# A decoder layer on eight cores: where the late weight chunks are kept, when they are loaded, and which engine makes their low halves

## The edit

The output projection's four chunks no longer share high-half buffers of the ring; the places of all later chunks are dealt anew. SyncE issues the chunks in another order (the output projection's first), and `C_GATE + 2` and `C_GATE + 3` are issued at the beginning of the expert stage, when the query of head 0 and of head 1 is done, not after the last row; they are split in the last head, between slots. The load of `g_ple` follows them, with a semaphore of its own. VectorE makes every low half; GpSimd's list `ON_POOL` (seven chunks) goes away. The high half of `C_WQ + 1` is made ahead of the expert stage.

```diff
--- before.py
+++ after.py
@@ -111,14 +111,16 @@
         return ("L", n % W_RING), ("H", n % W_RING)
 
     t, own_span = [("T", i) for i in PREFIX], ("T", OTHER)
+    low, high = [("L", i) for i in range(W_RING)], [("H", i) for i in range(W_RING)]
     places = {n: ring(n) for n in range(C_R + 1)}
     places[C_R + 1] = t[0], t[1]
-    out = ((t[2], ("H", 2)), (("M", 0), ("H", 0)), (("M", 1), ("H", 1)), (("M", 2), ("M", 3)))
-    raw = (t[3], t[4], t[5], ("L", 2), ("L", 0), own_span, ("L", 1), t[0])
-    gate = ((("H", 0), t[5]), (("H", 1), ("L", 0)), (("H", 2), own_span), (t[3], ("L", 1)))
-    places.update({C_OUT + i: at for i, at in enumerate(out)})
-    places.update({C_WQ + h: (raw[h], t[4] if h in range(2, PH, 2) else t[1]) for h in range(PH)})
-    places[C_PLE] = t[2], ("L", 2)
+    places.update({C_OUT + i: at for i, at in enumerate(((t[2], t[3]), (t[4], t[5]), (("M", 0), ("M", 1)), (low[2], ("M", 2))))})
+
+    raw = (low[0], own_span, high[2], high[0], low[1], t[0], t[2], t[3])
+    rounded = (high[1], t[1])
+    places.update({C_WQ + h: (raw[h], rounded[h % 2]) for h in range(PH)})
+    places[C_PLE] = t[4], high[2]
+    gate = ((t[5], high[0]), (low[2], low[1]), (low[0], t[0]), (own_span, high[1]))
     places.update({C_GATE + i: at for i, at in enumerate(gate)})
     return places
 
@@ -128,8 +130,6 @@
 
 
 
-
-    ON_POOL = (C_OUT, C_OUT + 1, C_OUT + 2, C_OUT + 3, C_WQ, C_WQ + 1, C_GATE + 2)
 
     def __init__(self, nc, sem, rings, src):
 
@@ -137,7 +137,7 @@
         self.places = chunk_places()
         before = {("T", t) for t in PREFIX}
         self.landed = {p: sem(f"w_landed_{p[0]}{p[1]}") for p in sorted(before | {raw for raw, _ in self.places.values()})}
-        self.hi_done, self.lo_done, self.lo_done_pool = sem("w_hi_done"), sem("w_lo_done"), sem("w_lo_done_pool")
+        self.hi_done, self.lo_done = sem("w_hi_done"), sem("w_lo_done")
 
         self.used = {}
 
@@ -185,14 +185,13 @@
         self.wait_free(act, n, self.places[n][1])
         self.nc.scalar.activation(self.part(n, 0), self.raw(n), ACT.Copy).then_inc(self.hi_done, 1)
 
-    def lo(self, eng, n):
-        eng.wait_ge(self.hi_done, n)
-        ops, done = (self.nc.gpsimd, self.lo_done_pool) if n in self.ON_POOL else (self.nc.vector, self.lo_done)
-        ops.tensor_tensor(self.part(n, 1), self.raw(n), self.part(n, 0).bitcast(F32), ALU.subtract).then_inc(done, 1)
+    def lo(self, dve, n):
+        dve.wait_ge(self.hi_done, n)
+        self.nc.vector.tensor_tensor(self.part(n, 1), self.raw(n), self.part(n, 0).bitcast(F32), ALU.subtract)\
+            .then_inc(self.lo_done, 1)
 
     def wait_lo(self, pe, n):
-        alike = [m for m in range(1, n + 1) if (m in self.ON_POOL) == (n in self.ON_POOL)]
-        pe.wait_ge(self.lo_done_pool if n in self.ON_POOL else self.lo_done, len(alike))
+        pe.wait_ge(self.lo_done, n)
 
 
 def inverse_root(nc, steps, v, y, t, half):
@@ -433,12 +432,12 @@
             W.load(sp, C_GV + 1)
             for t in PREFIX[:KT_TILES - 2]:
                 load_x_before(t, m["unit_done"], units.index((C_VB + 1, t)) + 1)
-            for n in (C_R, C_R + 1, C_OUT, C_OUT + 1, *range(C_WQ, C_WQ + 4), C_OUT + 2, C_OUT + 3):
+            for n in (*range(C_R, C_OUT + 4), C_WQ + 2, C_WQ, C_WQ + 1, C_WQ + 3, C_WQ + 4):
                 W.load(sp, n)
 
             sp.wait_ge(*W.left["T", OWN])
             sp.dma_start(keys, a["keysT"]).then_inc(s["keys_in"], 16)
-            for n in range(C_WQ + 4, C_GATE + 2):
+            for n in range(C_WQ + 5, C_GATE + 2):
                 W.load(sp, n)
 
         def gpsimd(pool):
@@ -482,8 +481,6 @@
                 pool.wait_ge(m["xb_hi"], i + 1)
                 G.tensor_tensor(x_before[t][1], x_before_raw[t], x_before[t][0].bitcast(F32), ALU.subtract)\
                     .then_inc(m["xb_lo"], 1)
-            for n in W.ON_POOL[:-2]:
-                W.lo(pool, n)
 
         def scalar(act):
             A = nc.scalar.activation
@@ -622,7 +619,7 @@
                     square_heads()
                     cat_hi(0)
                 if u == ATT + 2 * AH + 1:
-                    W.hi(act, C_OUT + 2)
+                    W.hi(act, C_OUT + 3)
                 if units[u][0] == "kx":
                     kx_part(u - KX)
                 else:
@@ -641,18 +638,20 @@
                     W.hi(act, C_R)
                 if u == KX + KD:
                     W.hi(act, C_R + 1)
+                if u == KX + KD + 1:
+                    W.hi(act, C_OUT)
                 if u == KX + KD + 2:
-                    W.hi(act, C_OUT)
+                    W.hi(act, C_OUT + 1)
                 if u == KX + KD + 3:
-                    W.hi(act, C_OUT + 1)
 
                     A(o_t[:, 0:1], gT[:, 0:1], ACT.Silu)
+                    W.hi(act, C_OUT + 2)
 
             act.wait_ge(m["unit_copied"], plain[-1])
             A(opened, opened, ACT.Silu).then_inc(m["opened"], 1)
-            W.hi(act, C_OUT + 3)
+            W.hi(act, C_WQ)
             cat_hi(1)
-            W.hi(act, C_WQ)
+            W.hi(act, C_WQ + 1)
             for c in range(NC_):
                 act.wait_ge(m["x_turned"], c + 1)
                 A(hT[0][:, 2 * c:2 * c + 2, :], columns(x_turned(ps, c)), ACT.Copy).then_inc(m["hT_hi"], 1)
@@ -876,14 +875,20 @@
                     copy_state()
                 if u == KX + KD + 2:
                     W.lo(dve, C_R + 1)
+                if u == KX + KD + 3:
+                    W.lo(dve, C_OUT)
                 if u == ATT + 2 * AH:
                     output(AH - 1)
+                    W.lo(dve, C_OUT + 1)
+            W.lo(dve, C_OUT + 2)
             cat_lo(0)
             heads_roots()
             dve.wait_ge(m["opened"], 1)
             steps(TT(opened, opened, g_gla, ALU.mult))
             open_heads()
+            W.lo(dve, C_OUT + 3)
             cat_lo(1)
+            W.lo(dve, C_WQ)
             dve.wait_ge(m["peer_in"], 16)
 
             def lo_of_hT(c):
@@ -896,6 +901,8 @@
                 dve.wait_ge(m["out_done"], c + 1)
                 cols = slice(c * CW, (c + 1) * CW)
                 TT(xg[:, cols], ps[:, OUT_BANKS[c], 0:CW], g_peer[:, cols], ALU.mult).then_inc(m["x_scaled"], 1)
+                if c == 1:
+                    W.lo(dve, C_WQ + 1)
                 if c >= 2:
                     lo_of_hT(c - 2)
             lo_of_hT(NC_ - 2)
@@ -1270,11 +1277,11 @@
 
         AHEAD = 0
 
-        SPLIT = {(PH - 3, 13): C_PLE, (PH - 2, 4): C_GATE, (PH - 2, 12): C_GATE + 1}
+        SPLIT = {(PH - 3, 13): C_PLE, (PH - 2, 4): C_GATE, (PH - 2, 12): C_GATE + 1, (PH - 1, 4): C_GATE + 2, (PH - 1, 8): C_GATE + 3}
 
         HALF = TOPK // 2
 
-        names = ("q_copied q_turned g_in final_in iota x_scaled turned hT_hi hT_lo summed rstd dve q_done qr_ready s_done "
+        names = ("q_copied q_turned g_in g_ple_in final_in iota x_scaled turned hT_hi hT_lo summed rstd dve q_done qr_ready s_done "
                  "s_ready dots_done geled weighed diag_ready rows_used half_used expert_ready gate_ready over_ready exped "
                  "p_hi p_lo e_done e_ready x2_ready gate_done opened x3_ready out_ready stored").split()
         m = {n: sem(f"x_{n}") for n in names}
@@ -1287,12 +1294,10 @@
             for done in s["mix_done"]:
                 sp.wait_ge(*done)
             sp.dma_start(embed[:, 0:KP * P], a["pT"]).then_inc(m["g_in"], 16)
-
-            sp.wait_ge(row_in[(LAST - 1) % RING], 16 * ((LAST - 1) // RING + 1))
-            sp.dma_start(g_ple[:], a["g_ple"].partition_broadcast(P)).then_inc(m["g_in"], 16)
-            sp.wait_ge(row_in[LAST % RING], 16 * (LAST // RING + 1))
             for n in range(C_GATE + 2, C_END):
                 W.load(sp, n)
+            sp.dma_start(g_ple[:], a["g_ple"].partition_broadcast(P)).then_inc(m["g_ple_in"], 16)
+            sp.wait_ge(row_in[LAST % RING], 16 * (LAST // RING + 1))
             sp.dma_start(g_final[:], a["g_final"].partition_broadcast(P)).then_inc(m["final_in"], 16)
             for half in range(2):
                 cols = slice(half * BANK, (half + 1) * BANK)
@@ -1307,7 +1312,6 @@
             nc.gpsimd.iota(iota_i[:], pattern=[[1, TOPK]], base=0, channel_multiplier=0).then_inc(m["iota"], 1)
             pool.wait_ge(m["iota"], 1)
             nc.gpsimd.tensor_copy(iota[:], iota_i[:]).then_inc(m["iota"], 1)
-            W.lo(pool, C_WQ + 1)
             for i in range(SLOTS):
                 if i % HALF == 0:
                     pool.wait_ge(m["expert_ready"], i // HALF + 1)
@@ -1317,7 +1321,6 @@
                 nc.gpsimd.indirect_dma_start(rows[i % RING][:], None, a["experts"],
                                              bass.IndirectOffsetOnAxis(ap=expert[:, i:i + 1], axis=0))\
                     .then_inc(row_in[i % RING], 16)
-            W.lo(pool, C_GATE + 2)
 
         def scalar(act):
             A = nc.scalar.activation
@@ -1360,7 +1363,6 @@
 
             query(0)
             score(0)
-            W.hi(act, C_WQ + 1)
             softmax(0)
```

(6 more changed lines are left out.)

## What the kernel has to compute

```python
for i in range(DEPTH):                      # DEPTH is 1
    h = rms_norm(x, g_mix[i])
    proj = h @ w_in[i]                      # weight chunks 0 to 11
    ...                                     # gated linear attention, dilated attention
    x = x + jnp.concatenate([oa, ob], axis=-1) @ w_out[i]      # chunks C_OUT, 12 to 15
    x = x + peer(rms_norm(x, g_peer[i]), w_peer_q[i], peer_sub_keys[i], peer_u[i], peer_v[i])
    gate = jax.nn.sigmoid(rms_norm(x, g_ple[i]) @ w_ple_gate[i])   # chunks C_GATE, 25 to 28
    x = x + (p[i] @ w_ple_proj[i]) * gate                      # chunk C_PLE, 24
return rms_norm(x, g_final)

def peer(h, w_q, sub_keys, u_table, v_table):
    qr = (hf @ w_q).reshape(t, PEER_HEADS, 2, PEER_HALF)       # chunks C_WQ, 16 to 23, one for each head
    ...                                     # top 16 of 16 x 16 key pairs: 8 x 16 = 128 experts a token
    gates = jax.nn.softmax(best, axis=-1)
    ub = jnp.take(u_table, ib, axis=0)
    a = jnp.einsum('td,thkd->thk', xb, ub)
    act = jax.nn.gelu(a, approximate=False) * gb
    vb = jnp.take(v_table, ib, axis=0)
    return jnp.einsum('thk,thkd->td', act, vb)
```

## The kernel as it stood

| | |
|---|---|
| time, median of 3 runs | 698.81 us (697.92 to 699.62) |
| profiled execution, slowest core (core 2) | 700.4 us |
| spans of the 8 cores | 684.5 to 700.4 us |
| PE busy | 541.4 us (77%) |
| DVE busy | 411.3 us (59%) |
| ACT busy | 295.7 us (42%) |
| POOL busy | 247.2 us (35%) |
| gather queue | 134.23 MB, 57.0% of the DMA engines' time |
| SyncE's queue | 43.94 MB, 20.2% |
| first gather issued, core 2 | 264.76 us |
| last row landed, core 2 | 671.78 us |

### One profiled run, no edit

How to read it: one execution, slowest core, us unless ns; L and a number is a source line. 1 busy time by engine, 2 the same in 40 slices (tenths; PEclk the granted TensorE clock), 3 DMA queues, 4 the chain that set the end, 5 groups by cost and what they waited for, 6 DMA issues and landing times.

```text
span 700.4 us, 7079 instructions; the slowest of 8 cores (684.5 to 700.4 us)
## 1 busy us (share of the span) xinstructions
PE 541.4 (77%) x2420; PEld 356.7 (51%) x2420; DVE 411.3 (59%) x872; ACT 295.7 (42%) x633; POOL 247.2 (35%) x176
## 2 busy tenths in 40 slices
PE   3898989999999856776775875975866857867565
PEld 3897889988889743332331432422422422422145
DVE  3957468543533466755746747647638647653357
ACT  5730645243225443344353533534434443543343
POOL 2997032032005823423333333432533335334211
PEclk9999999699999985899999998998999989989988
DMA  8842253141069876999999999999999999999980
GB/s 226 292 129 59 73 163 98 61 121 61 1 205 321 271 234 224 322 327 345 333 337 337 324 344 342 333 334 318 341 335 332 342 326 330 331 346 327 342 286 30
DMA packets 33206, 178.62 MB, mean 255 GB/s; under 512 B 3713, under 2 KB 10258, under 8 KB 13074
## 3 DMA queue, kind: packets, MB, share of 16 engines
q0 software_dynamic: 18432, 134.23, 57.0%
q1 hardware_dynamic: 14738, 43.94, 20.2%
HBM read 177.24 MB, written 0.52 MB: 254 GB/s over the span
## 4 chain that ended last, share of the span: by engine, by line
PE 39%; DMA 36%; DVE 14%; ACT 6%; issue 3%; POOL 0%; SPq 0%; DVEq 0%; ACTq 0%
DMA x_rows<-in_experts,x_expert 32%; PE ps L1593 10%; PE ps L916 8%; DVE x_rows L1488 4%; PE ps L925 4%; PE ps L1110 2%; PE ps L1643 2%; DMA big_raw<-in_xT 2%; PE ps L1098 2%; PE ps L1206 1%; DMA m_late_raw<-in_w_chunks 1%; PE ps L1064 1%; PE ps L1076 1%; ACT x_diag L1359 1%; DVE big L191 1%
## 5 line engine op out<-in xcount | busy, mean ns | idle before, releaser
L1593 PE MATMUL ps<-x_rows,x_diag 128*128 128x512 f32 x508 | 267.2, 655 | 109.8 <-ACT x_diag L1359 109.4
L1488 DVE CUSTOM_DVE_ANT_0 x_rows<-x_rows,xg 128x1024 f32<-128x1024 f32 x128 | 156.1, 1225 | 147.1 <-DMA x_rows<-in_experts,x_expert 146.5
L1317 POOL DMA_INDIRECT x_rows<-in_experts,x_expert x128 | 143.6, 1122 | 255.0 <-PE ps L1593 245.3
L1593 PEld LDWEIGHTS ps<-x_rows,x_diag 128*128 128x128 f32 x508 | 94.7, 205 | 237.3 <-ACT x_diag L1359 162.1
L1350 ACT ACTIVATE x_acts<-x_dots,s_norm 128x1 f32<-128x1 f32 x128 | 37.6, 294 | 221.7 <-DVE x_dots L1488 220.8
L916 PE MATMUL ps<-w_H,big 128*128 128x256 f32 x320 | 65.6, 300 | 0.0
L1565 PE MATMUL ps<-big,hT 128*128 128x256 f32 x168 | 55.1, 430 | 7.2 <-POOL big L191 7.0
L916 PEld LDWEIGHTS ps<-w_H,big 128*128 128x128 f32 x320 | 54.7, 206 | 0.7 <-issue 0.6
L1359 ACT ACTIVATE x_diag<-s_ident,x_weight 128x128 f32<-128x128 f32 x127 | 51.0, 401 | 4.2
L916 PE MATMUL ps<-w_L,big 128*128 128x256 f32 x160 | 47.4, 296 | 0.0
L1565 PEld LDWEIGHTS ps<-big,hT 128*128 128x128 f32 x168 | 30.5, 218 | 26.8 <-issue 19.7
(11 more groups left out here) (291 smaller groups left out, 845.1 us busy)
## 6 DMA issues: line engine op xcount, KB each, us to landing
w_L_raw<-in_w_chunks SPq DMA_DIRECT2D x13, 1024.0 KB, 7.7
big_raw<-in_w_chunks SPq DMA_DIRECT2D x8, 1024.0 KB, 10.8
big_raw<-in_xT SPq DMA_DIRECT2D x8, 512.0 KB, 12.5
big_raw<-in_x_before SPq DMA_DIRECT2D x6, 512.0 KB, 4.2
w_H_raw<-in_w_chunks SPq DMA_DIRECT2D x3, 1024.0 KB, 9.4
m_late_raw<-in_w_chunks SPq DMA_DIRECT2D x2, 1024.0 KB, 10.1
x_rows<-in_experts,x_expert POOLq DMA_INDIRECT x128, 13.6
m_k_raw<-in_w_chunks SPq DMA_DIRECT2D x1, 1024.0 KB, 10.5
```

Source lines behind the costliest of these rows:

```text
L1317: nc.gpsimd.indirect_dma_start(rows[i % RING][:], None, a["experts"], bass.IndirectOffsetOnAxis(ap=expert[:, i:i + 1], axis=0))\
L1488: V.tensor_tensor_reduce(out=u, in0=u, in1=xg[:], scale=1.0, scalar=0.0, op0=ALU.mult, op1=ALU.add, accum_out=dots[:, i:i + 1]).then_inc(m ...
L1593: last = mm(ps[:, 4 + half, :], diag[i % DIAG][:], rows[i % RING][:, D + half * BANK:D + (half + 1) * BANK], start=(i == 0), stop=(i == LA ...
```

## Timing with the edit

Change in run time: -0.28%.

The changed kernel takes 698.1 us (median of 20 runs, 695.5 at the lowest), the kernel before 699.75 us beside it (20 runs). The ratio is 0.9972, with an interval of 0.9960 to 0.9984: 2.0 us less, inside the forecast range and close to the forecast difference of 2.3 us. Some executions have cores with a granted clock of 0.90 or less and take longer; the medians given here include them, while ratios and means over executions leave them out.

The account below looks back on a forecast made before the run. The 16 DMA engines were taken as the limit from about 266 to 672 us. Queues: -9 + 7 = -2 us; after the last row -0.3; so 698.8 - 2.3 = 696.5 us, range 693 to 700.5.

Parts of the forecast that it names:

- What bounds the kernel: From about 266 to 672 us the 16 DMA engines are the limit, busy all the time at 333 GB/s in the gather.
- The price of the two chunks: Two 1 MB chunks loaded ahead of the gather's end add 6.3 to 7.6 us of queue time, about 7.
- The lost 9.7 us ahead of the gather: DMA time idle between 250 and 270 us, while VectorE picks the first experts; 8.5 to 9.5 us of it get used.
- The first gather 5.3 us sooner: With GpSimd quiet beside VectorE, the first gather goes out near 259.5 us instead of 264.8.
- The cast: 128x32 cast took 3.51 us under a GpSimd low half; 3.2 us of that were to reach the end.
- The multiplication's stall: 128x512 multiplication took 4.09 us under a GpSimd low half; 2 us were to reach the end, as TensorE still has work.
- VectorE's added halves fit into its waits: The low halves that VectorE takes over, 2.3 us each, fit into times when it waits anyway.
- The forecast for the other side: VectorE's added halves delay selection, loads in flight hold up first rows, 7 us only partly won back: 701 us; slower 0.16.
- After the last row, -0.3 us: Behind the last row, TensorE runs 96 matmuls in one piece, last low half in time for the last 24: -0.3 us.

## Afterwards

### Why the prediction was right, and which of its terms were off

The forecast was a gain of 2.3 us (696.5 us from 698.8) as a difference of two larger terms: an earlier gather, about -9 us of idle DMA time, against +7 us for two more 1 MB chunks ahead of the last row. Measured were 2.0 us. Both large terms were right to 1 us; that their difference came out so close is partly luck, as the last part of this section shows.

**The main cause.** The small gain is what is left of two effects. VectorE, no longer held up by GpSimd, picks the first experts sooner, which together with the new places and order is worth 8 us; the two chunks loaded ahead of the last row take 6 of them back. With the two chunks put back behind the last row and the rest of the change kept, the kernel took 692.0 us beside 700.4 for the one before (ratio 0.9886, 8 us less); with the six low halves back on GpSimd and the early loads kept, the ratio was 1.0057, 4 us more than the kernel before; with both undone, so that only places and order differ, 1.0030, 2 us more. The changed kernel has 0.9972.

**What bounds the kernel: right.** The forecast said that what counts is how many bytes the DMA queues have to move and how soon they run without a gap. Loading the last two chunks twice, 2.1 MB more and no other work, moved the last row by 6.1 us; not loading them ahead of it moved it by 6.4 us the other way. The rate of the gather is 337 GB/s, so 2.1 MB are 6.2 us. The Trainium skill, "DMA: Bandwidth & Descriptors", section "Issuing engines are not separate DMA queues", says that DMAs of all issuing engines run on the same 16 DMA engines and interleave; by that rule SyncE's loads and GpSimd's gather share one capacity, and these two runs agree.

**The price of the two chunks, about 7 us: right, a little high.** It was 6.1 to 6.4 us at the last row, 5.9 to 6.5 us in the mean span of the cores, and 4.6 to 6.0 us in the time of the slowest core.

**The lost 9.7 us ahead of the gather: right.** The forecast was that 8.5 to 9.5 us of it would be used, read on one core. Over eight cores, idle DMA time in the 90 us behind the first late load fell from 13.8 to 4.0 us. With the two chunks loaded late it was 6.2 us, so most of the gap closed without them, and they filled 2.2 us. In the changed kernel the loads alone last until the first gathers are out (on core 2 the DMA share is 1.00 from 250 to 260 us, and the first gather goes out at 255.3), so the sooner start of the gather meets a full queue. When five useless additions on GpSimd made the first gather go out 2.4 us later, idle time was 3.3 us and the last row came no later. That is why the earlier start and the extra bytes cannot be added up as if they were independent: VectorE's low halves are worth 10 us with the loads late (ratio 1.0030 to 0.9886) and 6 us with them early (1.0057 to 0.9972).

**The first gather 5.3 us sooner: too small.** On core 2 it was 7.3 us from the same starting point (68.1 to 60.8 us). The cast gave its 3.3 us. The multiplication's stall was taken as 2 us, as TensorE has other work meanwhile; but TensorE stood idle for 1.97 us behind it, and then its granted clock was at the lower of its two levels, 1.2 GHz (PE clock 0.50), as the window of core 2 before the change shows:

```profile
237.60:239.40 1.80, 1.80 (x10) 1.80 (x10) 0.20 (x1) 1.28 (x1) 1.67 (x2) 0.50 0.94 323
```

Over the stretch from 230 to 240 us the clock was 0.83, and the next 48 matmuls of the output projection took 7.2 us. In the changed kernel it is 1.00 and 48 of them take 6.0 us. The last columns of the output projection are ready 4.2 us sooner, not 2. The miss hardly touched the forecast time, because the gap that the sooner gather closed had been counted by itself, from the DMA share.

**That VectorE's added halves fit into its waits: right.** They take 2.28 us each where GpSimd took 4.5 to 5.0, and the first gather goes out 60.8 us behind the first late load on every core; before it was 65.4 to 68.1. The forecast for the other side (VectorE delays the selection, and the time is 701 us) did not come.

**After the last row, -0.3 us: too small.** It was -1.1 us on the mean of the cores (28.8 to 27.7). The early loads are worth 0.4 us of that: with them late it is 28.1. The other 0.7 us came without them, in both runs with late loads in which VectorE made the low half of `C_GATE + 2` (28.1 and 28.2 us); whether that or the new places did it wasn't separated.

**A term that was missing.** The two chunks are split in the last head, at slots 4 and 8. ScalarE then works 1.9 us and VectorE 2.3 us for each, and the last rows are asked for late: the last gather waited 5.5 us for a free buffer, where with the split behind the last row none of the last eight on this core waited over 2.6 us. Last gather issued and its dot product, on core 2, in the timelines of the changed kernel:

```profile
654.23 1.65 POOL L1321 DMA_INDIRECT x_rows<-in_experts,x_expert  x1 [5.53 <-PE ps L1591]
```

```profile
663.07 1.22 DVE L1487 CUSTOM_DVE_ANT_0 x_rows<-x_rows,xg 128x1024 f32<-128x1024 f32 x1 [1.39 <-DMA x_rows<-in_experts,x_expert]
```

That is 8.8 us from issue to dot product; before it was 13.4 us. I read the short way as a sign of an emptier queue. The windows of the last 5 us, after and before:

```profile
658.07:663.07 5.00, 3.99 (x10) 1.57 (x9) 1.62 (x4) 1.98 (x6) 0.00 (x0) 1.00 0.78 298
```

```profile
666.80:671.80 5.00, 2.69 (x7) 0.83 (x6) 1.46 (x4) 1.98 (x6) 0.00 (x0) 1.00 0.97 336
```

About 1 us of queue time is lost at the end (1.25 against 0.2 us on the mean). With the split behind the last row it is 0.1 us.

**The sum of the terms, luck, and what stays open.** -9.8 us of idle time, +6.2 us of bytes and +1.0 us at the end make -2.6 us to the last row; the trace shows -1.6, and -1.1 behind it, -2.7 together. The mean span of these two executions fell by 3.0 us (694.7 to 691.7). But over all recorded executions (15 before, 18 changed) the mean core gained only 0.7 us, 692.6 to 691.8; the slowest core gained 2.0 us because it now lies 4.3 us above the mean instead of 5.9. The forecast had no term for the differences between cores, and its -2.3 us are -2 in the queues and -0.3 behind them. So the two large terms were right, and the agreement of their small difference with the 2.0 us is luck in part. Which term takes the missing microsecond or two on the mean core stays open.

The same holds for the 2 us by which new places and order alone are slower with GpSimd at work: the mean core was 0.3 us slower (692.9), and the slowest lay 7.3 us above the mean. Why the cores differ more there was not separated.

**Why VectorE was held up.** Operations of VectorE took the rest of a GpSimd operation's time when they met one: the cast of 128x32 took 3.51 us instead of 0.18, an operation on 128x4 took 4.43 instead of 0.16. Five GpSimd additions of 128x768 whose result nobody reads made three operations on 128x1 take 1.15 to 1.32 us instead of 0.22, and the first gather go out 2.4 us later, so it isn't a wait for data. The Trainium skill, "SBUF — State Buffer", section "Who interferes with whom", says that GpSimd has only ports shared with VectorE, that a VectorE instruction with two SBUF inputs contends with a GpSimd instruction that reads SBUF, that one in a two-port mode, which a copy or cast can enter, contends with GpSimd too, and that the one that comes second blocks until the first is done. The traces agree for the operations named here, if the cast was in such a mode, which no trace shows.

### What to carry to other kernels

Before moving loads out of the tail, ask what the tail really waits for: here TensorE had 96 matmuls to do meanwhile, the late loads were hidden but for 0.4 us, and moving them into a stretch where the DMA engines are the limit cost their full bytes over bandwidth, 6 us for 2 MB. Judge the parts of a change apart: one was worth 8 us and the other took 6 of them back. And where the slowest core is the time, compare the mean core too: here it gained 0.7 us of the 2.0. An engine that shares a path with the critical one should be quiet while the critical one does short operations in a chain, even if its own work is off the path.

### What the runs showed of the hardware that I had not expected

The size of the held-up operation did not matter: with the six low halves back on GpSimd, operations on four elements per partition took 4.43 and 4.42 us instead of 0.16, one after the other, each beside one GpSimd operation. Which operation was caught hung on about half a microsecond: on one core the chain of these small operations ended 0.5 us before GpSimd began, and the first gather went out after 66.2 us; on another it was still running, and that took 71.6 us. So with GpSimd at work the cores differed by up to 6.5 us in the time to the first gather (66.2 to 72.7), and the slowest of them sets the time; with GpSimd quiet all eight agreed within 0.05 us.
